# A two-layer trunk on eight cores: dense transposes, first weights behind x, units between the parts of the long filter, and the second out-projection ahead of the first up-projection

## What was changed

The product of units 0 to 3 is now transposed by VectorE from a dense tile into a dense tile (`atr`), and ScalarE copies it to its scattered place in `conv`. At the start, the weights of unit 1 and on are requested when part of x is there, and the second tile of x behind weights. Units 8 and 9 of tile 6 lie between parts of the long filter. A second buffer `y1` (beside `y`) lets the out-projection of tile 1 run ahead of the first up-projection; the LayerNorm sums of tiles 0 and 1 and five of the norms' sums are made by matmuls on the parts, with no GpSimd adds. The transposes for the third tile and on are spread over the residual adds, and the last tile's output is scaled by VectorE and by ScalarE with GpSimd, and stored in eight parts. The diff is cut to its core; of VectorE's and TensorE's orders the parts around the filter are shown.

```diff
+PE_SUMMED = [("n1", 0, 0), ("n2", 0, 0), ("n1", 1, 7), ("n2", 1, 0), ("fin", 1, 7)]
+def norm_at(i):
+    return (6, 4, 4, 4, 4, 4, 3)[i]
 def pe_order():
     out = []
...
     out.append(("N", "n1", 0, 0))
     for i in range(NT - 1):
-        for u in range(10):
+        for u in range(10 if i < 6 else 8):
             unit(0, i, u)
-            if u == 4:
+            if u == norm_at(i):
                 out.append(("N", "n1", 0, i + 1))
     for l in range(L):
         if l == 1:
-            for u in range(4, 10):
-                if u == 5:
+            for u in range(4, 8):
+                unit(1, 6, u)
+                if u == 4:
                     out.append(("N", "n1", 1, 7))
-                unit(1, 6, u)
         for u in range(4):
             unit(l, 7, u)
         for j in range(4):
             for b in range(8):
                 out.append(("C", l, j, b))
-        for u in (4, 5):
-            unit(l, 7, u)
+            if j in (1, 2):
+                unit(l, 6, 7 + j)
+        unit(l, 7, 4)
         out.append(("LA", l, 0))
         out.append(("LQ", l, 0))
-        for u in (6, 7):
+        for u in (5, 6, 7, 8):
             unit(l, 7, u)
         for oc in range(8):
             out.append(("O", l, 0, oc))
-        unit(l, 7, 8)
+            if oc == 4:
+                out.append(("LA", l, 1))
+                out.append(("LQ", l, 1))
+        unit(l, 7, 9)
         out.append(("N", "n2", l, 0))
-        unit(l, 7, 9)
-        out.append(("LA", l, 1))
-        out.append(("LQ", l, 1))
+        for oc in range(8):
+            out.append(("O", l, 1, oc))
         for i in range(NT):
...
                     if j in A_SLOTS and i >= 1:
                         unit(1, i - 1, A_SLOTS[j])
-            if i + 1 < NT:
+            if 1 <= i < NT - 1:
                 for oc in range(8):
                     out.append(("O", l, i + 1, oc))
-                    if oc == 3 and l == 1 and i >= 1:
+                    if oc == 3 and l == 1:
                         out.append(("N", "fin", 1, i - 1))
-            elif l == 1:
+            elif l == 1 and i == 7:
                 out.append(("N", "fin", 1, i - 1))
             for oc in range(8):
                 out.append(("D", l, i, oc))
                 if oc == 1 and i + 1 < NT:
                     out.append(("N", "n2", l, i + 1))
-                if oc == 3 and i + 2 < NT:
+                if oc == 2 and i + 2 < NT:
                     out.append(("LA", l, i + 2))
                     out.append(("LQ", l, i + 2))
     out.append(("N", "fin", 1, 7))
...
         yacc = sb("yacc", [128, 2048 + 3 * 1024], F32)
         lnb = sb("lnb", [128, 2048], F32)
         tmpI = sb("tmpI", [128, 2, T], F32)
-        abf = sb("abf", [128, 2, T], BF16)
+        abf = sb("abf", [128, T], BF16)
...
+        def y_of(i):
+            return y1 if i == 1 else y
...
                 n = l * NT + i
-                if i > 0:
+                if i > 1:
                     q.wait_ge(o_done, 8 * n)
+                else:
+                    q.wait_ge(cv_done, 32 * (l + 1))
                 q.wait_ge(ys_out[l], 16 * (i + 1))
-                dma(out=y[:, 4:8, :], in_=sY[n * 128:(n + 1) * 128, :].rearrange("p (j t) -> p j t", j=4)).then_inc(ys_in, 16)
+                dma(out=y_of(i)[:, 4:8, :], in_=sY[n * 128:(n + 1) * 128, :].rearrange("p (j t) -> p j t", j=4)).then_inc(ys_in[n % 2], 16)
...
                 dma(out=x3[0][:, 2 * k:2 * k + 2, :], in_=x_d[0:128, 2 * k * T:(2 * k + 2) * T].rearrange("p (c t) -> p c t", c=2)).then_inc(x0_in[k], 16)
+            q.wait_ge(w0_in[2], 16)
             load_x(0, 1)
...
                 q.wait_ge(consts_set, 4)
-                q.wait_ge(sqa_made, 7 * k + 7)
+                if (kind, l, i) in SUMMED_PE:
+                    for c in range(NCH):
+                        q.wait_ge(sq_made, 8 * k + c + 1)
+                        mm(ps[:, b, :], lhsT=ones1024[:], rhs=sq[:, c % 4, :], start=c == 0, stop=c == 7).then_inc(sq_read, 1)
+                    return
+                q.wait_ge(sqa_made, 7 * SUMMED_POOL[(kind, l, i)] + 7)
                 mm(ps[:, b, :], lhsT=ones1024[:], rhs=sqs[:, k % 2, :], start=True, stop=True).then_inc(n_done, 1)
...
             def ln_sum(l, i):
                 n = l * NT + i
-                q.wait_ge(lsum_made, 6 * n + 6)
+                if i < 2:
+                    for s in range(2):
+                        b = bank(("LA", "LQ")[s], l, i)
+                        for j in range(4):
+                            q.wait_ge((at_made, asq_made)[s], 4 * n + j + 1)
+                            ins = mm(ps[:, b, :], lhsT=ones512[:], rhs=(aT, asq)[s][:, j, :], start=j == 0, stop=j == 3)
+                    ins.then_inc(ln_done, 1)
+                    return
+                q.wait_ge(lsum_made, 6 * ln_pooled(l, i) + 6)
                 b = bank("LA", l, i)
...
+                    ins = mm(ps[:, b, :], lhsT=W[:, c, (oc % 2) * 128:(oc % 2 + 1) * 128], rhs=y_of(i)[:, c, :], start=c == 4, stop=c == 3)
                 ins.then_inc(o_done, 1)
...
+            def to_conv(l, i, u):
+                e = GLUS[(l, i, u)]
+                q.wait_ge(tr_made, e + 1)
+                if l == 1:
+                    q.wait_ge(at_made, 4 * i + 4)
+                act(out=conv[:, u * 32:u * 32 + 32, 2 + 16 * i:18 + 16 * i], in_=atr[:].rearrange("p (b c) -> p c b", b=16),
+                    func=AF.Identity).then_inc(conv_in, 1)
...
-            def ln_squares(l, i):
+            def ln_squares(l, i, js=range(4)):
                 n = l * NT + i
-                for j in range(4):
+                for j in js:
                     q.wait_ge(at_made, 4 * n + j + 1)
-                    q.wait_ge(lsum_made, 6 * n)
+                    q.wait_ge(ln_done, n)
                     act(out=asq[:, j, :], in_=aT[:, j, :], func=AF.Square, bias=pcol(l * PL + P_CAB + j), scale=1.0).then_inc(asq_made, 1)
...
-                act(out=y[:, j, :], in_=lnt[:, j % 2, :], func=AF.Silu, bias=pcol(l * PL + P_LNB + j),
+                if i == 1:
+                    q.wait_ge(cv_done, 32 * (l + 1))
+                else:
+                    q.wait_ge(o_done, 8 * n)
+                act(out=y_of(i)[:, j, :], in_=lnt[:, j % 2, :], func=AF.Silu, bias=pcol(l * PL + P_LNB + j),
                     scale=pcol(l * PL + P_LNG + j)).then_inc(ya_made, 1)
...
-                        if u == 5:
+                        if u == 4:
                             root("n1", 1, 7)
                 for u in range(4):
                     in_evict(l, 7, u)
...
+                    if u > 0:
+                        to_conv(l, 7, u - 1)
                     if l == 1 and u in (0, 2):
                         expand(1, u // 2)
-                for j in range(4):
-                    conv_evict(l, j)
-                    if j < 2:
-                        expand(l, j + 2)
+                to_conv(l, 7, 3)
+                conv_evict(l, 0)
+                expand(l, 2)
+                conv_evict(l, 1)
+                expand(l, 3)
+                in_evict(l, 6, 8)
+                conv_evict(l, 2)
+                ln_squares(l, 0, (0, 1, 2))
+                conv_evict(l, 3)
+                ln_squares(l, 0, (3,))
                 in_evict(l, 7, 4)
-                in_evict(l, 7, 5)
-                ln_squares(l, 0)
                 ln_mu2(l, 0)
                 ln_root(l, 0)
+                in_evict(l, 7, 5)
+                ln_silu(l, 0, 0)
                 in_evict(l, 7, 7)
-                for j in range(4):
+                for j in (1, 2, 3):
                     ln_silu(l, 0, j)
-                for c in range(NCH):
+                in_evict(l, 7, 8)
+                ln_squares(l, 1)
+                for c in range(5):
                     square("n2", l, 0, c)
-                in_evict(l, 7, 8)
-                root("n2", l, 0)
-                ln_squares(l, 1)
                 ln_mu2(l, 1)
                 ln_root(l, 1)
+                for c in range(5, 8):
+                    square("n2", l, 0, c)
+                root("n2", l, 0)
+                for j in range(4):
...
+                q.wait_ge(x_added, 8 * XADDS[("D", 1, 7)] + c + 1)
+                act(out=x3[1][:, c, :], in_=x3[1][:, c, :], func=AF.Identity, scale=pcol(P_GF + c)).then_inc(fin_scaled, 1)
         def vector_engine():
             q = Queue(nc.vector)
...
-                    v.scalar_tensor_tensor(out=abf[:, e % 2, :], in0=ps[:, BANK[("I", l, i, u, 0)], :], scalar=pcol(c0), in1=tmpI[:, k % 2, :],
+                    q.wait_ge(tr_made, e)
+                    v.scalar_tensor_tensor(out=abf[:], in0=ps[:, BANK[("I", l, i, u, 0)], :], scalar=pcol(c0), in1=tmpI[:, k % 2, :],
                                            op0=ALU.add, op1=ALU.mult).then_inc(prod_made, 1)
                     q.wait_ge(prod_made, k + 1)
-                    if l == 1:
-                        q.wait_ge(at_made, 4 * i + 4)
```

(113 more changed lines are left out.)

252 lines of the change are left out of this document (146 added, 106 removed).

## The program it belongs to

```python
def token_mixer(h, w_in, b_in, conv_a_w, conv_a_b, ln_a_g, ln_a_b, conv_b_w, w_out):
    u = jnp.einsum("bsd,de->bse", h, w_in) + b_in
    a_val, a_gate, g_b, g_c, v_sc = jnp.split(u, [512, 1024, 1536, 2048], axis=-1)
    a = a_val * jax.nn.sigmoid(a_gate)
    a = causal_dwconv(a, conv_a_w) + conv_a_b          # 31 taps
    a = jax.nn.silu(layernorm(a, ln_a_g, ln_a_b))
    s = g_b * causal_dwconv(g_c * v_sc, conv_b_w)      # 3 taps
    return jnp.einsum("bse,ed->bsd", jnp.concatenate([a, s], axis=-1), w_out)

def conv_ffn(h, w_up, conv_f_w, w_down):
    u = causal_dwconv(jnp.einsum("bsd,df->bsf", h, w_up), conv_f_w)   # 3 taps
    gate, val = jnp.split(u, 2, axis=-1)
    return jnp.einsum("bsf,fd->bsd", jax.nn.silu(gate) * val, w_down)

def reference(...):
    for l in range(2):
        x = x + token_mixer(rmsnorm(x, mix_norm_g[l]), ...)
        x = x + conv_ffn(rmsnorm(x, ffn_norm_g[l]), ...)
    return rmsnorm(x, final_norm_g)
```

## Where the time went without the edit

| what | before |
|---|---|
| time, median of 3 (lowest) | 3034.74 us (3026.84) |
| profiled execution, its time | 3027.32 us |
| its span, slowest core (all cores) | 3026.3 us (3009.4 to 3026.3) |
| TensorE matmul (PE) busy | 2730.5 us, 90% |
| VectorE (DVE) busy | 2204.0 us, 73% |
| ScalarE (ACT) busy | 1319.6 us, 44% |
| GpSimd (POOL) busy | 1116.8 us, 37% |
| PE busy in 0 to 76 us (granted clock) | 41.39 us (1.00) |
| PE busy in 76 to 303 us (granted clock) | 191.66 us (0.91 to 0.95) |
| PE busy in 303 to 600 us (granted clock) | 235.16 us (0.89) |
| PE busy in 600 to 1800 us | 1149.74 us |
| PE busy in 1800 to 2000 us (granted clock) | 149.28 us (0.86, 0.90) |
| PE busy in 2970 to 3026 us (granted clock) | 35.34 us (0.84) |
| mean DMA rate | 170 GB/s |

### One profiled run, no edit

How to read it: one execution, slowest core, us unless ns; L and a number is a source line. 1 busy time by engine, 2 the same in 40 slices (tenths; PEclk the granted TensorE clock), 3 DMA queues, 4 the chain that set the end, 5 groups by cost and what they waited for, 6 DMA issues and landing times.

```text
span 3026.3 us, 44675 instructions; the slowest of 8 cores (3009.4 to 3026.3 us)
## 1 busy us (share of the span) xinstructions
PE 2730.5 (90%) x12620; PEld 1223.1 (40%) x12620; DVE 2204.0 (73%) x2745; ACT 1319.6 (44%) x2581; POOL 1116.8 (37%) x1289
## 2 busy tenths in 40 slices
PE   5888867999999999999999987699999999999997
PEld 2333333434444444444444434244434434444443
DVE  4778776777776869687785847677877868787865
ACT  2322434454453544445453515444453535344442
POOL 3212123444343343434332321344444444444432
PEclk9999888999999999999999998899999999999998
DMA  9655427576675848566575543455555555565563
GB/s 189 140 133 118 133 77 160 174 182 194 181 212 166 222 149 220 188 189 209 178 215 165 179 163 145 143 159 166 177 169 188 161 166 179 164 190 178 161 181 125
DMA packets 112575, 513.76 MB, mean 170 GB/s; under 512 B 12944, under 2 KB 13072, under 8 KB 104976
## 3 DMA queue, kind: packets, MB, share of 16 engines
q1 hardware_dynamic: 108864, 461.62, 47.3%
q0 software_dynamic: 3472, 49.29, 10.8%
HBM read 518.20 MB, written 85.98 MB: 200 GB/s over the span
## 4 chain that ended last, share of the span: by engine, by line
PE 57%; DVE 16%; issue 10%; DMA 7%; POOL 5%; ACT 5%; DVEq 0%; ACTq 0%; POOLq 0%; SPq 0%
PE ps L676 28%; PE ps L642 11%; PE ps L687 10%; PE ps L667 6%; DMA ringg<-sU 6%; DVE hup L975 3%; DVE yacc L1077 2%; POOL lnt L1236 2%; DVE rstd L960 2%; DVE yacc L1080 1%; POOL sqa L1218 1%; DVE hin L975 1%; ACT sq L775 1%; ACT yacc L841 1%; DVE scv L1019 1%
## 5 line engine op out<-in xcount | busy, mean ns | idle before, releaser
L676 PE MATMUL ps<-hup,ringg 128*128 128x512 bf16 x5632 | 1258.4, 383 | 89.4 <-DVE yacc L1080 65.0
L676 PEld LDWEIGHTS ps<-hup,ringg 128*128 128x128 bf16 x5632 | 551.5, 99 | 785.0 <-issue 151.9
L1077 DVE SCALAR_TENSOR_TENSOR yacc<-ps,prm_sb,yacc 128x511 f32<-128x511 f32 x704 | 527.7, 750 | 173.0 <-ACT tails L846 165.9
L642 PE MATMUL ps<-hin,ringg 128*128 128x512 bf16 x2560 | 603.8, 393 | 50.9 <-DVE hin L975 49.6
L1263 POOL TENSOR_TENSOR ringg<-yacc 128x512 bf16<-128x512 f32 x352 | 448.7, 1275 | 494.8 <-ACT yacc L853 460.8
L687 PE MATMUL ps<-ringg 128*128 128x512 bf16 x2816 | 618.0, 380 | 5.9 <-POOL ringg L1263 5.9
L1080 DVE SCALAR_TENSOR_TENSOR yacc<-ps,prm_sb,yacc 128x510 f32<-128x510 f32 x704 | 527.0, 749 | 76.0 <-DVE yacc L1077 3.6
L841 ACT ACTIVATE yacc<-ps,prm_sb 128x512 f32<-128x512 f32 x704 | 473.8, 682 | 133.8 <-PE ps L676 112.4
L853 ACT ACTIVATE yacc<-yacc 128x512 f32<-128x512 f32 x352 | 222.3, 632 | 502.0 <-POOL yacc L1254 495.2
L687 PEld LDWEIGHTS ps<-ringg 128*128 128x128 bf16 x2816 | 276.3, 98 | 340.8 <-issue 10.9
L642 PEld LDWEIGHTS ps<-hin,ringg 128*128 128x128 bf16 x2560 | 256.1, 100 | 383.0 <-issue 105.6
(11 more groups left out here) (81 smaller groups left out, 1737.5 us busy)
## 6 DMA issues: line engine op xcount, KB each, us to landing
ringg<-sU SPq DMA_DIRECT2D x352, 512.0 KB, 4.2
ringg<-sD SPq DMA_DIRECT2D x176, 512.0 KB, 3.3
ringg<-sI SPq DMA_DIRECT2D x80, 512.0 KB, 4.6
ringg<-sO SPq DMA_DIRECT2D x64, 512.0 KB, 4.1
sU<-wU POOLq DMA_DIRECT2D x22, 1024.0 KB, 11.8
xb<-x SPq DMA_DIRECT2D x8, 2048.0 KB, 20.7
xa<-x SPq DMA_DIRECT2D x7, 2048.0 KB, 14.2
sD<-wD POOLq DMA_DIRECT2D x10, 1024.0 KB, 10.6
```

The lines of the kernel that those rows point to most:

```text
L642: ins = mm(ps[:, b, :], lhsT=W[:, c, t * 128:(t + 1) * 128], rhs=hI[i % 2][:, c, :], start=c == 0, stop=c == 7)
L676: ins = mm(ps[:, b, :], lhsT=W[:, c, t * 128:(t + 1) * 128], rhs=hU[:, c, :], start=c == 0, stop=c == 7)
L1077: v.scalar_tensor_tensor(out=a[:, 1:T], in0=ps[:, b, 0:T - 1], scalar=pcol(wc + 1), in1=a[:, 1:T], op0=ALU.mult, op1=ALU.add).then_inc(tap ...
```

## On the chip

The kernel now needs 2.9% less time.

| what | before | after |
|---|---|---|
| runs behind the ratio | 3026.84, 3034.74 us | 2936.95, 2940.98, 2950.45 us |
| median of all runs | 3136.06 us | 2945.72 us |
| profiled execution, its time | 3027.32 us | 2940.98 us |
| its span, slowest core | 3026.3 us | 2939.9 us |
| PE, DVE, ACT, POOL busy | 2730.5, 2204.0, 1319.6, 1116.8 us | 2723.8, 2124.9, 1370.2, 1064.2 us |

The kernel became faster: the ratio is 0.971, 95% interval 0.9648 to 0.9772. Some executions of both kernels had one die slowed down, and they stand in the medians of all runs but not in the ratio; 2.9% of 3030 us is 88 us. PE's 2723.8 us counts 12433 matmuls, while 12679 weight loads stand in the same trace: some matmul records are missing, so the two busy times of TensorE can't be compared to the microsecond.

The account below looks back on a forecast made before the run. TensorE bounds the kernel (90% of the span), so only its idle time can be won. Terms 6+54+8+12+8-9 = 79 us, less 14 because waits shift, gave 65 us: 2965 us, range 2930 to 3005.

Parts of the forecast that it names:

- Around the long filter, 27 us per layer, 54 in all: 387.40 to 461.77 us: of 39 us idle, 12 stay with VectorE setting the pace; 27 us less per layer, 54 in all.
- a term of their own: LayerNorms and five norms: 59 more TensorE matmuls of 0.22 us, 13 us, partly in idle time, so a cost of 9.
- Sums on TensorE in place of GpSimd: Around the long filter: TensorE's waits for GpSimd's sums, 25.7 and 25.8 us per layer, go by putting the sums on TensorE.
- The wait before the filter, 4 us per layer: Before the long filter: the wait for transposes of 2.44 us gives 4 us per layer, 8 in all.
- The first up-projection, 12 us: At the first up-projection, which stalls for weights and VectorE: a gain of 12 us.
- Cheaper transposes give nothing in the steady first stage: Steady first stage, 44.1 us per tile: VectorE is saturated behind the fifth unit, without long transposes there, so no gain.
- Start, 6 us: At the start, x lands at 25.5 us beside ten weight loads; holding back eight or nine might give 6 us.
- End, 8 us: At the end: TensorE's sum, the shared scaling and an output stored in parts give 8 us.
- The strongest way to the other side: VectorE's strided transposes and both residual adds queue ahead of the first up-projection, giving back 30 us; ending near 3000 us.

## Afterwards

### Why the total came close and the reasons did not

The largest single cause of the outcome, a third of it, is the new order of the LayerNorm's tail inside the tile loop: GpSimd's last product and ScalarE's last SiLU now stand ahead of the last sum of squares and the last square, so ScalarE reaches the next tile's filter taps 7.0 us behind its first up-projection matmul instead of 11.7. With only that tail put back (on VectorE, GpSimd and ScalarE together; the three were not undone apart) the changed kernel took 2972.6 us instead of 2941.0, and TensorE's wait of some 6 us for the first filter taps returned in each of layer 1's six tiles; with only the new order in the loop the old kernel went from 3027.3 to 3003.9 us (medians), 23.8 us of it in layer 1's loop, where the full change gained 24.3. Of these 24.3 us 18.3 are shorter waits, and the rest are matmuls that no longer run at half clock (granted clock 0.971 before, 0.994 after).

The prediction forecast 65 us and 2965 us; 88 us came, by the ratio 0.971. Two of its steps failed. It gave the tile loops, where TensorE has the same work in both kernels, nothing and no reason for that; they gained 18.8 and 24.3 us. And it gave the stretch around the long filter 54 us, where 32 us of idle or slow time went away and, after the matmuls that this cost, 23.6 us were gained. That the time lay in the range is luck: a term that was left out and one that was too large cancelled each other in part.

Single parts undone one at a time cost, in means of eight cores, 27.8 us (LayerNorm tail), 20.4 (second out-projection), 12.9 (dense transposes), 12.0 (start) and 10.9 us (LayerNorm sums), together 84 of the 83 us between the traces. This close a sum proves little: 11.8 us of the second figure and 7.9 us of the fourth lie in layer 0's loop, in waits for weights and a lower clock that these parts don't explain. By the ratios only the first piece is clear of the noise: 0.9813 (0.9789 to 0.9836) against the changed kernel's 0.971 (0.9648 to 0.9772), while the intervals of the other four, with ratios of 0.9755 to 0.9774, overlap with it.

- **Around the long filter, 27 us per layer, 54 in all.** This is the term that was mis-sized. From the filter's end to the first up-projection both layers together gained 23.6 us: the stretch took 74.2 us in each layer and takes 77.0 and 75.3, with 13.8 us more of out-projection in it, and with 19 more matmuls of sums, 4.1 us, which the prediction counted as a term of their own. Without these the gain is 32 us, against 54. (The two units more that it names lie between the filter's parts, ahead of this stretch.) The prediction left 12 us of idle time there; in layer 1 TensorE has 53.6 us of work (six units at 3.46, two out-projections at 13.8, 24 matmuls of sums at 0.216) in 75.3 us, so 21.7 us are idle or slow; on the slowest core it is idle for 16.2 of 74.5 us. VectorE was not the pace either: it is busy for 52.8 of these 74.5 us. The waits that end last are for ScalarE (TensorE's rows, then ScalarE's):

```profile
1855.39 0.38 PE L673 MATMUL ps<-sq,ones 128*128 128x512 bf16 x1 [0.22 <-ACT sq L841]
1859.38 0.90 PE L673 MATMUL ps<-sq,ones 128*128 128x512 bf16 x2 [3.61 <-ACT sq L841]
1862.11 0.58 PE L673 MATMUL ps<-sq,ones 128*128 128x512 bf16 x1 [1.83 <-ACT sq L841]
...
1867.26 1.29 PE L730 MATMUL ps<-yacc,ringg 128*128 128x512 bf16 x2 [2.87 <-ACT yacc L912]
1870.42 0.58 PE L730 MATMUL ps<-yacc,ringg 128*128 128x512 bf16 x1 [1.87 <-ACT yacc L912]
1873.03 4.00 PE L730 MATMUL ps<-yacc,ringg 128*128 128x512 bf16 x9 [2.02 <-ACT yacc L912]
...
1869.47 0.81 ACT L912 ACTIVATE yacc<-lnt,prm_sb 128x512 bf16<-128x512 f32 x1 [1.65 <-POOL lnt L1360]
1872.07 0.81 ACT L912 ACTIVATE yacc<-lnt,prm_sb 128x512 bf16<-128x512 f32 x1 [1.79 <-POOL lnt L1360]
```

  The timeline shows the norm's eight matmuls (L673) held up 3.61 us, since ScalarE does two steps of the LayerNorm between the fifth and the sixth square, and then the second out-projection (L730) held up three times, 2.87, 1.87 and 2.02 us, for its SiLUs. ScalarE itself waited 1.65 and 1.79 us for GpSimd's products before the last two of them, and GpSimd for VectorE's centring, which stands in VectorE's queue between the steps of the norm: the whole chain of the LayerNorm sets the time there, not one engine's load. Between 1813 and 1887.5 us the granted clock is 0.89; it was 0.77 in 1853 to 1927 us before.
- **Sums on TensorE in place of GpSimd.** The mechanism was right: with GpSimd's sums put back the kernel took 2960.2 us, and 9.4 us of waits for them returned in layer 1. But of the 25.8 us that TensorE waited for them there before, the new order around them had already taken away the greater part.
- **The wait before the filter, 4 us per layer.** From layer 1's first unit to the filter's end it was 2.2 us. In layer 0 it was a loss, as the filter ended at 390.1 us instead of 385.4, behind the same matmuls of units and filter and though TensorE's first unit began 10.3 us earlier.
- **The first up-projection, 12 us.** It was 17.8 us (11.9 and 5.9 us, from its first matmul to the first down-projection, less the out-projection of 13.8 us that has left this stretch): with the second out-projection ahead, VectorE's scalings and the weights have time to come. With that out-projection put back behind, TensorE waited up to 8.3 us at once for the scalings, and the kernel took some 22 us more.
- **Cheaper transposes give nothing in the steady first stage.** True in direction, and better than true: they cost. A tile went from some 44.1 to between 44.6 and 45.7 us, though VectorE is busy for 140 of 227 us there instead of 177; and with scattered transposes the filter started 6.9 us earlier, since ScalarE's copies delay the next tile's squares. What the step overlooked is that the same units also stand in layer 0's tile loop. There the waits for VectorE's taps were 21.7 us before and are 5.9 (means of eight cores). The loop's new order alone, on the old kernel, took them to 10.3 us, yet gained only 2.6 us in that loop; undoing the dense form alone in the changed kernel cost 16.3 us there. So most of that loop's 18.8 us hangs on the dense form, less what the landing of the weights changes from kernel to kernel (up to 8 us).
- **Start, 6 us.** With the first transfers and the first norm put back, the filter started 3.4 us later and the first down-projection 4.3; the whole kernel lost 12.0, of which 7.9 are in layer 0's loop and not explained.
- **End, 8 us.** From the last matmul of the sum to the end of the span it was 16.2 us and is 14.5, and 1.2 us came ahead of it: about 3 us. The shared scaling gave nothing, as the last section shows.
- **The strongest way to the other side**, VectorE's transposes and adds queued ahead of the first up-projection for 30 us, did not happen. It took each transpose back for 2.44 us; those of `conv` to `lnb` took 1.07 us in the old trace.

### What to carry to other kernels

An engine far from its limit can hold up the one at its limit through the order of its queue alone: ScalarE was 44% and GpSimd 37% busy, and the last SiLU behind the last square held TensorE up for 6.8 us per tile, of which some 2 us are left now, and brought a slow clock besides. Before forecasting a change, read the border between two stages in all engines, not only the stretch that its title names, and look for every place where the changed helper is called. A wait that is taken away uncovers the next one: of a stretch's idle time take off only the part for which the next chain of waits has been walked through.

### What the runs showed of the hardware

- A transpose of 128x512 bf16 on VectorE took 2.44 us into a target whose successive elements lie 260 bytes apart, 1.07 us from such a source into a dense target, and 0.71 us dense to dense. By the Trainium skill's page "SBUF — State Buffer" (Door 1: The DMA port swizzle), accesses that leave a 16-byte line pay a penalty; the three durations agree in direction. ScalarE's copy from the dense tile into runs of 16 elements of `conv` took 1.08 us.
- VectorE and GpSimd slowed each other at the end. VectorE's scaling of 128x512 f32, both inputs in SBUF, took 5.39 us for eight alone before; after, five took longer, the first three of them beside three multiplies of GpSimd (timeline, first before, then after, and the durations of VectorE's first three after, min/median/max in ns):

```profile
3014.45 5.39 DVE L975 SCALAR_TENSOR_TENSOR xb<-xb,prm_sb,rstd 128x512 f32<-128x512 f32 x8
```

```profile
2929.86 6.51 DVE L1074 SCALAR_TENSOR_TENSOR xb<-xb,prm_sb,rstd 128x512 f32<-128x512 f32 x5
2929.90 4.60 POOL L1486 TENSOR_TENSOR xb<-xb,rstd 128x512 f32<-128x512 f32 x3 [41.70 <-DVE rstd L1059]
```

```profile
L1074 DVE SCALAR_TENSOR_TENSOR xb<-xb,prm_sb,rstd x3: 1744/1746/1848, 2929.9 to 2933.3; 128x512 f32<-128x512 f32 x3
```

  A scaling took 0.75 us alone and 1.74 to 1.85 us beside GpSimd, and the two behind GpSimd's last multiply took 0.74 us again. GpSimd's first multiply took 1.26 us and the other two 1.71 us. The Trainium skill's page "SBUF — State Buffer" (Who interferes with whom) has it that a VectorE instruction with two SBUF inputs contends with a GpSimd instruction that reads SBUF; these rows agree.
- About a wait of 7.2 us TensorE's granted clock was 0.50 for 10.3 us, from 2.9 us into the wait to 5.9 us behind it; from the end of a wait of 2.5 us on it was 0.50 for 3.4 us. In both cases it then went back to 1.00.
